# Own and past tokens grouped, whole transposes, a value slab behind the first scores, and the softmax division on GpSimd

### Which function is being tuned?

```
q = norm(h) @ w_q                          # 16 heads of 64; k, v shared, 4 heads
s = q k^T / 8 + alibi                      # 66 queries x 210 keys in each core
p = exp(s - m) / (sum(exp(s - m)) + exp(sink - m))
h = h + (p @ v) @ w_o
up = norm(h) @ w_up                        # 1024 -> 2 x 2816
up = causal depthwise conv of width 3      # needs the 2 tokens before
h = h + (silu(gate) * val) @ w_down
out = norm(h)                              # 64 own tokens in each core
```

### What does the change do?

- `packed` becomes `packed_own` and `packed_past`: all own matmuls of a projection's piece come first, then all past ones; in the output projection they are grouped by two k. The buffers of weights are given back in the past pass.
- `turned` transposes the whole 128 rows of both halves at once, own and past into one PSUM bank each. Own and past columns are then copied or scaled apart, and the pieces of the up projection go through a new SBUF tile `u66` (own tokens by ScalarE, past ones by VectorE) from which the convolution reads.
- The second slab of the values is computed after the first scores, in one bank with the first, and scaled on VectorE after the first `soft`.
- GpSimd multiplies each group of four heads' exponentials by their reciprocal sums; the probabilities are transposed without `shares`.
- `fold2` and `fold4` are made on VectorE later, before the last `outputs_copy`.

```diff
-        x1_ps = lambda q: ps[:, 2 + q, 0:4 * NQ]
         up_ps = lambda j: ps[:, 6 * (j % 2), :]
         up_past = lambda j: ps[:, 6 * (j % 2) + 1, 0:256]
-        ut_ps = lambda q: ps[:, 4 + q, 0:4 * NQ]
+        turned_own = lambda bank, q, tiles: ps[:, bank, 0:tiles * P].rearrange("p (m q n) -> p q m n", m=tiles, q=2)[:, q]
+
+        def turned_past(bank, q, tiles):
+
+            per = tiles // 2
+            return ps[:, bank, 0:per * P].rearrange("p (i g n) -> p g i n", i=per, g=4)[:, 2 * q:2 * q + 2, :, 0:PAST]
+
+        def past_cols(o, q, tiles):
+
+            per = tiles // 2
+            return o[:, q, 0:tiles, 0:PAST].rearrange("p (g i) n -> p g i n", i=per)
+
+        by_half = lambda o: o.rearrange("p (q m) n -> p q m n", q=2)
...
+            eng.wait_ge(qt_full, 1)
+            for q in range(2):
+                ins = run(by_half(qt)[:, q, :, PAST:NQ], turned_own(4, q, 4), ACT.Copy)
+            ins.then_inc(qt_copied, 1)
             exponentials(0)
...
             def piece_taps(j):
                 eng.wait_ge(ut_full, j + 1)
+                n = FW[j] // P
+                if j >= 1:
+                    eng.wait_ge(conv1_done, 2 * j)
+                run(u66[:, :, 0:n, PAST:NQ], ps[:, 4, 0:FW[j]].rearrange("p (m q n) -> p q m n", m=n, q=2), ACT.Copy
+                    ).then_inc(own_back, 1)
+                eng.wait_ge(own_back, j + 1)
                 if j >= 1:
                     eng.wait_ge(actt_done, j)
                 for q in range(2):
                     for n in range(FW[j] // P):
                         m = q * KF + 4 * j + n
-                        ins = run(cv[q][:, n * CHUNK:(n + 1) * CHUNK], ut_ps(q)[:, n * NQ + PAST:(n + 1) * NQ], ACT.Copy,
+                        ins = run(cv[q][:, n * CHUNK:(n + 1) * CHUNK], u66[:, q, n, PAST:NQ], ACT.Copy,
                                   scale=cw[:, 1, PAST, m:m + 1])
                     ins.then_inc(tap1_done, 1)
...
-            def packed(own, past, x, k, weights, width, start, stop):
+            def packed_own(own, x, k, weights, width, start, stop):

                 for q in range(2):
-                    mm(own[q * CHUNK:(q + 1) * CHUNK, 0:width], x[:, k, PAST:NQ], weights[:, q * width:(q + 1) * width],
-                       start=start, stop=stop)
+                    ins = mm(own[q * CHUNK:(q + 1) * CHUNK, 0:width], x[:, k, PAST:NQ],
+                             weights[:, q * width:(q + 1) * width], start=start, stop=stop)
+                return ins
+
+            def packed_past(past, x, k, weights, width, start, stop):
+
                 for g in range(4):
                     part = slice(g * width // 2, (g + 1) * width // 2)
                     ins = mm(past[g * ROWS:(g + 1) * ROWS, 0:width // 2], x[:, k, 0:ROWS], weights[:, part],
                              start=start, stop=stop)
                 return ins

-            def unpacked(o, q, own, past, width):
-
-                per = width // 2 // P
-                rows = slice(q * CHUNK, (q + 1) * CHUNK)
-                for n in range(width // P):
-                    tr(o[:, n * NQ + PAST:(n + 1) * NQ], own[rows, n * P:(n + 1) * P], ident[rows, rows])
-                firsts = ident.rearrange("p (g c) -> p g c", g=4)[:, 2 * q:2 * q + 2, 0:PAST]
-                tiles_of = o[:, 0:2 * per * NQ].rearrange("p (g i n) -> p g i n", g=2, i=per)
-                for i in range(per):
-                    ins = mm(tiles_of[:, :, i, 0:PAST], past[:, i * P:(i + 1) * P], firsts, start=True, stop=True)
+            def turned(bank, own, past_bank, past, tiles):
+
+                for n in range(tiles):
+                    tr(ps[:, bank, n * P:(n + 1) * P], own[:, n * P:(n + 1) * P], ident)
+                for i in range(tiles // 2):
+                    ins = tr(ps[:, past_bank, i * P:(i + 1) * P], past[:, i * P:(i + 1) * P], ident)
                 return ins

             pe.wait_ge(dn_added, KD)
             pe.wait_ge(xq_done, KD)
-            for n in range(B_Q, B_O):
-                big_wait(n)
-                for i in range(2):
-                    k = 2 * (n - B_Q) + i
-                    ins = packed(o1, o1_past, xq, k, big[n % len(big)][:, i * D:(i + 1) * D], 512, k == 0, k == KD - 1)
-                ins.then_inc(big_used, 1)
+            two_k = lambda n, k: big[n % len(big)][:, k % 2 * D:(k % 2 + 1) * D]
+            for k in range(KD):
+                n = B_Q + k // 2
+                if k % 2 == 0:
+                    big_wait(n)
+                packed_own(o1, xq, k, two_k(n, k), 512, k == 0, k == KD - 1)
+            for k in range(KD):
+                n = B_Q + k // 2
+                ins = packed_past(o1_past, xq, k, two_k(n, k), 512, k == 0, k == KD - 1)
+                if k % 2 == 1:
+                    ins.then_inc(big_used, 1)

...
-            for half in range(2):
+            def values(half):
                 s = S_KV + 2 + half
-                pe.wait_ge(dn_added, KD)
                 pe.wait_ge(hi_done, s + 1)
                 lo_wait(pe, s)
                 for i in range(KD // 2):
                     k = half * (KD // 2) + i
-                    for n, (a, b) in enumerate(VP):
-                        o = ps[0:b - a, n, 0:KVH * HD]
+                    for n in (0, 1) if k < KD - 1 else (1, 0):
+                        a, b = VP[n]
+                        o = ps[0:b - a, 2, n * KVH * HD:(n + 1) * KVH * HD]
                         hi, lo = (w[:, s % NSPL, i * KVH * HD:(i + 1) * KVH * HD] for w in (w_hi, w_lo))
-                        mm(o, xkv[:, k, 0, a:b], hi, start=k == 0, stop=False)
+                        mm(o, xkv[:, k, 0, a:b], hi, start=k == 0 and n == 0, stop=False)
                         mm(o, xkv[:, k, 1, a:b], hi, start=False, stop=False)
-                        ins = mm(o, xkv[:, k, 0, a:b], lo, start=False, stop=k == KD - 1)
+                        ins = mm(o, xkv[:, k, 0, a:b], lo, start=False, stop=k == KD - 1 and n == 0)
                 ins.then_inc(slab_used, 1)

-            def query_transposes(half):
-                if half == 0:
-                    pe.wait_ge(q_copied, 1)
-                    pe.wait_ge(past_scaled, 1)
-                    pe.wait_ge(kt_done, 2)
-                unpacked(qt_ps(half), half, qtok, qpast, 512).then_inc(qt_full, 1)
+            def query_transposes():
+                pe.wait_ge(q_copied, 1)
+                pe.wait_ge(past_scaled, 1)
+                pe.wait_ge(kt_done, 2)
+                turned(4, qtok, 5, qpast, 4).then_inc(qt_full, 1)

             def scores(quad):
-                pe.wait_ge(qt_copied, quad // 2 + 1)
+                pe.wait_ge(qt_copied, 2)
                 if quad >= 1:
                     pe.wait_ge(score_done, quad)
-                else:
-                    pe.wait_ge(v_done, 2)
                 for s in range(4 * quad, 4 * quad + 4):
                     i, x = s // 2, s % 2
                     part = slice(x * HD, (x + 1) * HD)
@@ -1102,10 +1125,11 @@
                 pe.wait_ge(p_ready, quad + 1)
                 if quad >= 1:
                     pe.wait_ge(pt_copied, quad)
+                else:
+                    pe.wait_ge(v_done, 2)
                 for n, (a, b) in enumerate(VP):
                     for at in range(4):
-                        ins = mm(pt_ps(n, at, 1), prob[0:NQ, 4 * quad + at, a:b], shares[0:NQ, quad % 2, at, :],
-                                 start=True, stop=True)
+                        ins = tr(pt_ps(n, at, 1), prob[0:NQ, 4 * quad + at, a:b], ident[0:NQ, 0:NQ])
                 ins.then_inc(pt_full, 1)

...
                 big_wait(n)
                 for k in range(2 * quad, 2 * quad + 2):
-                    ins = packed(o1, o1_past, ot, k, big[n % len(big)][:, k % 2 * D:(k % 2 + 1) * D], 512, False,
-                                 k == KD - 1)
+                    packed_own(o1, ot, k, two_k(n, k), 512, False, k == KD - 1)
+                for k in range(2 * quad, 2 * quad + 2):
+                    ins = packed_past(o1_past, ot, k, two_k(n, k), 512, False, k == KD - 1)
                 ins.then_inc(big_used, 1)

-            for half in range(2):
-                query_transposes(half)
+            values(0)
+            query_transposes()
             residual_rows()
             scores(0)
+            values(1)
             scores(1)
             scores(2)
             transposes(0)
@@ -1162,8 +1188,7 @@
             output_projection(3)
...
             pe.wait_ge(h1_copied, 1)
             pe.wait_ge(h1_past_copied, 1)
-            for half in range(2):
-                unpacked(x1_ps(half), half, h1, h1_past, 512).then_inc(x1_full, 1)
+            turned(2, h1, 3, h1_past, 4).then_inc(x1_full, 1)

             def piece(j, between):
                 w = FW[j]
@@ -1171,18 +1196,20 @@
                     pe.wait_ge(up_copied, j - 1)
                     pe.wait_ge(past_copied, j - 1)
                 per = BIG // (2 * w)
+                at = lambda k: piece_end(j) - KD // per + k // per
```

(89 more changed lines are left out.)

### What did one profiled run look like?

How to read it: one execution, slowest core, us unless ns; L and a number is a source line. 1 busy time by engine, 2 the same in 40 slices (tenths; PEclk the granted TensorE clock), 3 DMA queues, 4 the chain that set the end, 5 groups by cost and what they waited for, 6 DMA issues and landing times.

```text
span 502.3 us, 10800 instructions; the slowest of 8 cores (498.6 to 502.3 us)
## 1 busy us (share of the span) xinstructions
PE 454.1 (90%) x4392; PEld 348.0 (69%) x4392; DVE 322.6 (64%) x692; ACT 226.6 (45%) x463; POOL 10.0 (2%) x13
## 2 busy tenths in 40 slices
PE   0718989999996999999999999999699999999995
PEld 0518879889996999999999999956554332233431
DVE  6879999788876999999998676621730103333311
ACT  1692211477564876767766565611341212221220
POOL 2000111000000000000000000000000000000000
PEclk9959999999998999999999999999869899999999
DMA  8900653659961698798987987692996499881000
GB/s 212 334 5 10 110 110 64 106 132 320 297 214 52 189 293 270 233 276 267 241 253 205 300 242 200 244 325 98 322 323 240 164 291 312 297 284 52 1 1 21
DMA packets 30685, 99.34 MB, mean 198 GB/s; under 512 B 3563, under 2 KB 13101, under 8 KB 25261
## 3 DMA queue, kind: packets, MB, share of 16 engines
q1 hardware_dynamic: 29117, 96.07, 63.5%
q10 hardware_dynamic: 1520, 2.58, 1.6%
HBM read 97.40 MB, written 1.25 MB: 196 GB/s over the span
## 4 chain that ended last, share of the span: by engine, by line
PE 82%; DVE 9%; ACT 4%; DMA 2%; issue 2%; SPq 0%; DVEq 0%; ACTq 0%
PE ps L958 20%; PE ps L1026 13%; PE ps L959 9%; PE ps L1030 7%; PE ps L962 4%; PE ps L960 4%; PE ps L961 4%; PE ps L1217 4%; PE ps L858 3%; DMA u<-uraw 2%; PE ps L1107 2%; PE ps L1043 2%; PE ps L914 1%; DVE cpow L1351 1%; PE ps L1039 1%
## 5 line engine op out<-in xcount | busy, mean ns | idle before, releaser
L1416 DVE TENSOR_TENSOR w_lo<-raw,w_hi 128x1024 fp32r<-128x1024 f32 (+1 forms) x88 | 104.7, 1195 | 20.4 <-ACT w_hi L647 20.4
L647 ACT ACTIVATE w_hi<-raw 128x1024 fp32r<-128x1024 f32 (+1 forms) x88 | 91.2, 1040 | 55.3 <-PE ps L959 30.2
L958 PE MATMUL ps<-xu,w_hi 128*128 128x424 f32 x176 | 55.9, 373 | 0.0
L958 PE MATMUL ps<-act,w_hi 128*128 128x420 f32 x176 | 53.2, 368 | 0.0
L960 PE MATMUL ps<-xu,w_hi 128*128 128x212 f32 x176 | 48.7, 277 | 3.4 <-DVE xu L1465 3.4
L962 PE MATMUL ps<-xu,w_lo 128*128 128x212 f32 x176 | 49.1, 279 | 0.0
L961 PE MATMUL ps<-xu,w_hi 128*128 128x212 f32 x176 | 48.7, 277 | 0.0
L858 PE MATMUL ps<-cst,win_t 128*128 128x128 f32 x256 | 32.6, 289 | 15.5 <-DVE win_t L1343 14.3
L959 PE MATMUL ps<-xu,w_lo 128*128 128x212 f32 x176 | 46.0, 261 | 0.0
L959 PE MATMUL ps<-act,w_lo 128*128 128x210 f32 x176 | 45.5, 259 | 0.0
L858 PEld LDWEIGHTS ps<-cst,win_t 128*128 128x128 f32 x256 | 31.1, 202 | 16.7 <-DVE win_t L1343 15.0
(11 more groups left out here) (313 smaller groups left out, 783.4 us busy)
## 6 DMA issues: line engine op xcount, KB each, us to landing
raw<-w_up SPq DMA_DIRECT2D x44, 512.0 KB, 5.5
raw<-w_glu SPq DMA_DIRECT2D x16, 512.0 KB, 10.6
raw<-w_dn SPq DMA_DIRECT2D x16, 448.0 KB, 5.6
big_act<-w_up SPq DMA_DIRECT2D x7, 1024.0 KB, 8.1
big<-w_up SPq DMA_DIRECT2D x6, 1024.0 KB, 18.2
big_raw<-w_up SPq DMA_DIRECT2D x5, 1024.0 KB, 5.0
big<-w_dn SPq DMA_DIRECT2D x5, 1024.0 KB, 6.9
toep<-kern_scratch SPq DMA_DIRECT2D x64, 64.0 KB, 3.1
```

The lines of the kernel that those rows point to most:

```text
L647: run(w_hi[:, s % NSPL, 0:n], raw_of(s), ACT.Copy).then_inc(hi_done, 1)
L958: mm(acc_of(a, 2 * n), hi, x[:, k, :, :].rearrange("p e n -> p (e n)"), start=start, stop=False)
L1416: tt(w_lo[:, s % NSPL, n], raw_of(s)[:, n], f32(w_hi[:, s % NSPL, n]), ALU.subtract).then_inc(lo_done, 1)
```

### How long did it take before?

| | before |
|---|---|
| time, median of 3 runs | 503.72 us (503.4 to 508.52) |
| the profiled execution's own time / its span | 504.11 / 502.3 us |
| spans of the 8 cores | 498.6 to 502.3 us |
| PE / DVE / ACT / POOL busy | 90% / 64% / 45% / 2% |
| share of the chain that ended last: PE / DVE / ACT | 82% / 9% / 4% |
| PE busy from 355 to 361 us | 2.0 of 6.0 us |
| granted TensorE clock, 361 to 371 us | 0.50 |
| granted TensorE clock, 398 to 480 us | 1.00 |

### What happened to the run time?

The kernel now needs 5.8% less time.

| | before | after |
|---|---|---|
| time, median | 504.2 us (4 runs, 503.4 to 508.52) | 475.93 us (4 runs, 475.07 to 495.66) |
| the profiled execution's own time / its span | 504.11 / 502.3 us | 475.49 / 473.7 us |
| PE / DVE / ACT / POOL busy | 90% / 64% / 45% / 2% | 90% / 68% / 49% / 4% |

The ratio is 0.9417, with a 95% interval from 0.9349 to 0.9486: faster by 28 us. In the run at 495.66 us two cores of one die had a lower granted clock (0.91, where the others had 0.96 to 0.97); it is left out of the ratio, though not of the median.

A forecast was written before the change was run, and what follows sets the result against it. From 331 to 502 us the chain was taken to run almost wholly over TensorE, plus attention gaps. Savings of 16.5 + 6.5 + 2.8 + 4.7 less 3.2 added gave 27 us, so 476.5 us, between 467 and 488.

The forecast's parts named there:

- Grouping: Query, output and up projections: own and past matmuls grouped save 0.26 us for each of 64 k, 16.5 us.
- switch of row group: Going between own and past matmuls at each k: claimed to cost 0.12 us, and an estimated 0.14 for the way back.
- Whole transposes: Sets of two half transposes, 1.86 us each, become six instructions at 1.0 us; 7.5 sets save 6.5 us.
- Value slab into the gap: Second value slab, 24 matmuls of 0.12 us, moves into a TensorE gap: saves 2.8 us; value scaling on VectorE adds 0.9.
- Probabilities: Attention: plain transposes of the probabilities issue half the instructions, so 9.4 us in all become 4.7.
- GpSimd: Path to the first probabilities: the GpSimd product of 840 columns takes 1.7 us in place of 0.44 for the shares.
- waits for later quads: Attention: quads after the first wait perhaps 1 us more.
- the new copies of the up pieces run beside TensorE: Up projection: the added copies were claimed to run alongside TensorE; no time was added for them in the sum.
- the transfers keep their lead: Transfers were claimed to stay ahead after the change; no time was added for them in the sum.

### Why was the prediction right, and which of its terms were off?

The measured time is 475.93 us, against a forecast of 476.5 between 467 and 488. The main cause was the one named first: TensorE no longer changes the width of its tiles twice for every k of 128 features, between the own tokens (two matmuls into 64 columns each) and the past ones (four into 32). With own and past matmuls by turns again and the rest of the change kept, the kernel took 490.83 us, 14.9 more; with the grouping alone in the kernel before, it took 491.55, 12.9 less than that kernel. In the stages that it touches, grouping is worth 13.7 us. That it is the width was shown by a kernel with the turns kept in the up projection but the past matmuls on tiles of 64 columns like the own ones: an own pair of matmuls then took 0.86 us instead of 1.01.

The forecast was a sum, and its terms miss in both directions:

- **Grouping, 64 k at 0.26, put at 16.5 us (the product is 16.6).** Measured 13.7 in the stages, 14.9 and 12.9 in the medians. The mechanism was right (what the forecast calls a switch of row group is a change of the tiles' width), but both factors were off. The price was too low: a turn costs 0.15 us on the own side and 0.14 on the past side, 0.29 together. The forecast took the own side from the down projection, 0.89 us per k, which is the busy length of 24 matmuls (5.32 us) divided by six k; that length overlaps its neighbours at both ends, and from start to start a k takes 0.86. The count was too high, since turns are saved and not k. Eight k in a group save seven pairs of turns, two k save one, and each piece of the up projection now has its transposes in the middle of the own matmuls, which costs an own-side turn. By the rows this is 2.0 us in the query projection and 1.9 in each of the six pieces, the half-wide one too. The output projection gained only 0.6 us (14.17 to 13.55) where the sum had 2.1: it is grouped by two k, and its first quarter now lies mostly in the half clock (4.0 of 4.8 us, where it was 3.0 of 4.6).
- **Whole transposes, 7.5 sets, 6.5 us.** A set within the up projection went from 1.86 to 0.81 us (the sum had 1.0), the query's from 1.86 to 0.66, the half set from 1.16 to 0.48. Against that, the set of `h` gained only 0.5 in all, since TensorE now waits 0.6 us until the scaled copies are there. Together 7.7 us: five times 1.05, and 1.2, 0.7 and 0.5.
- **Value slab into the gap, 2.8 us, less 0.9 of scaling.** Put back ahead of the scores, the kernel took 478.07 us, 2.1 more, in medians whose intervals overlap; the trace has 1.8. The net of 1.9 was right, from two parts each a little larger than assumed: the slab is 3.0 us, and 1.2 come back in the gap, 0.87 of scaling and the rest a wait for the slab's end.
- **Probabilities, 9.4 us to 4.7.** They went to 3.5 (1.16, 1.07, 0.63 and 0.62). There are half as many instructions, as forecast, but each also takes less: 0.63 us for 8 against 1.62 for 16, so 79 ns in place of 101. A tile of probabilities thus costs 0.08 us against 0.20, 2.6 times less. The page "TensorE: Matmul & The Clock Gate" of the Trainium skill speaks under "Terms" of a transpose mode that is 4 times faster for FP32. Here, with 66 columns, the measured ratio is 2.6.
- **GpSimd, 1.7 us for 0.44, and 1 us of waits for later quads.** It took 1.59, once; no later quad (group of four heads) waited. With VectorE making the diagonal matrices of the reciprocal sums again in place of the products on GpSimd, the kernel took 480.4 us, so this part of the change and the plain transposes are worth 4.5 us net, where the sum had 2.4.
- **Left out of the sum: the clock.** On the slowest core of the kernel before, the clock fell again after the transposes of `h` and was 0.50 from 395 to 397 us, so the first two k of the up projection took 4.75 us where two at full clock take 3.16. In the changed kernel TensorE came to them at full clock and stayed there. That is 1.6 us on this core. It is not the same on every core: one other core of the kernel before fell there too, and six did not; in the changed kernel none did.

So the grouping, 2.8 us under its term by the stages, was made good by transposes that cost less than assumed (1.2 us in the sets, 1.2 in the probabilities), by 1 us of waits that did not come and by a clock that stayed up. The total is closer than its parts, and that closeness is luck: no argument of the forecast says that they cancel. That the new copies of the up pieces run beside TensorE, and that the transfers keep their lead, held: in the whole second layer no wait of TensorE was for a transfer.

### What carries over to other kernels?

When matmuls use part of TensorE's columns, count how often the order of issue changes the width of the tiles, and put all of one width together over as many k as the weights' buffers allow. Read the price of a turn from the step between two starts that have no turn between them, and not from the busy length of a group: here the busy length gave 0.89 us per k and a turn of 0.12, the steps 0.86 and 0.15. Within one width (here 64 columns) matmuls to another bank with other stationary columns stood between at no cost to the own pair. That alone is no way out, though: the past matmuls then took 0.86 us per k in place of 0.43, and the kernel 493.51 us. And count turns, stage by stage, with the loop as the diff writes it (here by two k in one place and by eight in the others).

### What did the runs show of the hardware?

- Changing the width of TensorE's tiles between 64 and 32 columns cost 0.15 us on one side (an own pair of 1.01 in place of 0.86) and 0.14 on the other (four past ones, 0.57 in place of 0.43). At half the length of the matmuls it was the same: 0.58 in place of 0.43, and 0.36 in place of 0.22. Coming from transposes over all 128 columns, an own pair also took 1.01.
- The own pair took 0.86 us per k between past matmuls of the same width and when own pairs followed each other. The 0.88 that eight k in a row show on average (7.02 us) is the first pair at 1.01 and seven at 0.86.
- The slab in the gap did not keep the clock up. Of the 8.60 us between the end of the first scores and the first transposes in the changed kernel, the slab fills 3.0 and further scores 1.9, which leaves 3.7 idle; the granted clock was 0.50 from 358 to 368 us. In the kernel before, 1.9 of 6.17 us were filled, 4.3 idle, and the clock was 0.50 from 361 to 374.
- How long the clock stayed low there differed from core to core in the profiled executions. In the kernel before it was some 14 us on seven cores and 17 on one; in the changed kernel some 7 us on five cores and 10 on three, the slowest among them. With both value slabs ahead of the scores it was 10 on all eight, and with the diagonal matrices back 10 on four and 14 on four, so both parts of the change go with a shorter stretch; how much of their gain is the clock's was not measured apart.
